# Key factors and bonus weights of a bidirectional recurrence: from GpSimd to slots on VectorE

## Time and profile before

| what | before |
|---|---|
| median of three runs | 4936.94 us (4932.56 to 4938.16) |
| profiled execution | 4941.37 us, span 4939.7 us |
| TensorE busy over the span | 4517.5 us, 91% |
| VectorE busy | 1397.8 us, 28% |
| GpSimd busy | 483.7 us, 10% |
| stretch 3753 to 3864 us (one pair, 111 us) | TensorE 93.98, VectorE 65.08, ScalarE 42.10, GpSimd 34.27 us |

### The profile page before, as it was taken

The page is one execution under the profiler, slowest core; times in us unless marked ns, Lnnn a source line. Parts: engine busy times, 40 slices in busy tenths (PEclk is TensorE's granted clock), DMA queues, the critical chain, the costliest instruction groups (busy, mean ns, idle before and its releaser), DMA issues. The chain is left out here.

```text
span 4939.7 us, 97581 instructions
## 1 busy us (share of the span) xinstructions
PE 4517.5 (91%) x42795; PEld 2440.7 (49%) x42795; DVE 1397.8 (28%) x3442; ACT 1157.1 (23%) x2435; POOL 483.7 (10%) x561
## 2 busy tenths in 40 slices
PE   8999999998999899897999997996888888779998
PEld 6776444444444344653434442444666666533343
DVE  1032110010001120643222225123556555532222
ACT  2132111002101221633212221023333334221111
POOL 0000000000000102101000000126322232000000
PEclk9999999999999999998999998997999999889999
DMA  3143212122222212533877773334000010039998
GB/s 135 68 154 130 68 51 73 68 85 71 78 75 81 61 50 62 171 109 135 301 288 288 285 282 134 101 104 142 23 29 29 31 34 10 13 123 409 408 407 343
DMA packets 256433, 680.55 MB, mean 138 GB/s; under 512 B 23600, under 2 KB 66464, under 8 KB 255760
## 3 DMA queue, kind: packets, MB, share of 16 engines
q1 hardware_dynamic: 234048, 608.24, 33.8%
q0 software_dynamic: 21968, 66.07, 4.5%
HBM read 644.76 MB, written 26.74 MB: 136 GB/s over the span
## 5 line engine op out<-in xcount | busy, mean ns | idle before, releaser
L2257 PE MATMUL bank<-ring,arena 128*128 128x512 f32 x2592 | 1124.7, 594 | 17.3 <-DVE arena L1989 11.3
L2257 PEld LDWEIGHTS bank<-ring,arena 128*128 128x128 f32 x2592 | 558.1, 217 | 560.3 <-issue 474.7
L2639 PE MATMUL bank<-ring,arena 128*64 128x512 f32 x2048 | 471.8, 600 | 12.0 <-DMA ring<-in_moe_w 8.4
L2257 PE MATMUL bank<-arena,ring 128*128 128x512 f32 x1024 | 443.1, 595 | 1.6 <-ACT arena L1217 0.9
L1926 DVE TENSOR_TENSOR arena<-arena,bank 128x512 f32<-128x512 f32 x300 | 187.2, 683 | 649.1 <-PE bank L2612 580.1
L2257 PEld LDWEIGHTS bank<-arena,ring 128*128 128x128 f32 x1024 | 195.2, 191 | 247.1 <-issue 244.9
L2639 PEld LDWEIGHTS bank<-ring,arena 128*64 128x64 f32 x2048 | 139.9, 137 | 315.7 <-issue 309.3
L2665 PE MATMUL bank<-ring,arena 128*64 128x512 f32 x1024 | 230.9, 596 | 1.6 <-ACT arena L1432 1.6
L2430 PE MATMUL bank<-ring,arena 128*128 128x512 f32 x512 | 219.9, 592 | 0.0
L1425 ACT ACTIVATE arena<-bank 64x512 f32<-64x512 f32 x64 | 37.7, 589 | 666.8 <-PE bank L2639 666.8
L2901 PE MATMUL bank<-arena 64*64 64x128 f32 x3840 | 159.5, 273 | 6.3 <-issue 4.8
(11 more groups left out here) (418 smaller groups left out, 5562.8 us busy)
## 6 DMA issues: line engine op xcount, KB each, us to landing
ring<-in_moe_w SPq DMA_DIRECT2D x768, 512.0 KB, 7.7
ring<-in_w_in SPq DMA_DIRECT2D x21, 2048.0 KB, 7.7
ring<-in_ada_w SPq DMA_DIRECT2D x12, 2048.0 KB, 8.0
ring<-in_ada_w SPq DMA_DIRECT2D x24, 1024.0 KB, 5.4
ring<-in_w_up SPq DMA_DIRECT2D x8, 2048.0 KB, 9.1
ring<-in_w_down SPq DMA_DIRECT2D x8, 2048.0 KB, 7.9
ring<-in_na_w_qkv SPq DMA_DIRECT2D x6, 2048.0 KB, 8.1
ring<-in_w_in SPq DMA_DIRECT2D x8, 1024.0 KB, 6.3
```

The costliest lines, as they stand in the source:

```text
L2257: ins = mm(ps[:, 0:ncol], lhs(k), rhs(k), start=(k == 0 and first), stop=(k == nk - 1))
L2639: ins = mm(ps, x_chosen[:, b, k, 0:CAP_L], w[x][:, n * W:(n + 1) * W], start=(k == 0), stop=(k == KD - 1))
```

```diff
-        def factors(p):
...
-            for z in range(2):
-                az, B, T = I[f"a{z}"], bh[p % 2][z], th[p % 2][z]
-                link(G.tensor_tensor(T, az, across(k_a, NT), ALU.mult))
-                G.tensor_tensor(B, kk, az, ALU.mult)
-                link(G.tensor_tensor(T, T, across(k_a, NT), ALU.subtract))
-                link(G.tensor_tensor(T, T, I["k"], ALU.mult))
-                G.tensor_tensor(T, T, I["k"], ALU.add).then_inc(sem("rw_factors"), 1)
-        def weigh_bonus(p):
...
-        factors(0)
         for p in range(RW_PAIRS):
-            weigh_bonus(p)
             if p + 2 < RW_PAIRS:
-                pool.wait_ge(sem("rw_bonus_weighed"), p + 1)
+                pool.wait_ge(sem("rw_bonus_ready"), p + 1)
                 pool.wait_ge(sem("rw_scaled"), rw_scaled(p, "R", 1))
+                pool.wait_ge(sem("rw_factors"), 2 * (p + 1))
                 full(pool, "rw_side", p, "sum_ex", 1)
                 load_early(p + 2)
-            if p + 1 < RW_PAIRS:
-                factors(p + 1)
...
-        def sum_bonus(p):
-
-            dve.wait_ge(sem("rw_bonus_weighed"), p + 1)
-            V.tensor_reduce(bonus[:, p % 2, :], heads(yd[0]), AX, ALU.add).then_inc(sem("rw_bonus_ready"), 1)
+        def factor_t(p, z):
...
+            early_landed(dve, p)
+            link(V.scalar_tensor_tensor(T, I[f"a{z}"], -1.0, over(k_a, NT), ALU.add, ALU.mult))
+            V.scalar_tensor_tensor(T, T, 1.0, I["k"], ALU.add, ALU.mult).then_inc(sem("rw_factors_t"), 1)
+        def factor_b(p, z):
...
+            V.tensor_tensor(bh[p % 2][z], kk, I[f"a{z}"], ALU.mult).then_inc(sem("rw_factors"), 1)
+        def weigh_bonus(p, part):
...
+            if part == 1:
+                early_landed(dve, p)
+                link(V.tensor_tensor(w, I["a0"][:, 0:LT], I["a1"][:, 0:LT], ALU.add))
+                link(V.scalar_tensor_tensor(w, w, -2.0, over(k_a, LT), ALU.add, ALU.mult))
+            else:
+                link(V.scalar_tensor_tensor(w, w, 2.0, I["k"][:, 0:LT], ALU.add, ALU.mult))
+                link(V.tensor_tensor(w, w, I["r"], ALU.mult))
+                link(V.tensor_tensor(w, w, over(r_k, LT), ALU.mult))
+                V.tensor_reduce(bonus[:, p % 2, :], heads(w), AX, ALU.add).then_inc(sem("rw_bonus_ready"), 1)
...
-            if (g, lv) == (0, 5):
-                sum_bonus(p)
...
             if p + 1 < RW_PAIRS:
+                if (g, lv) in ((0, 5), (1, 5)):
+                    factor_t(p + 1, g)
+                if (g, lv) in ((1, 2), (2, 2)):
+                    factor_b(p + 1, g - 1)
                 for kind, z in SCALE.get((g, lv), ()):
                     scale(p + 1, kind, z)
+                if (g, lv) in ((2, 4), (2, 5)):
+                    weigh_bonus(p + 1, lv - 3)
```

More of the change, by code:

```diff
@@ L2036, in scale @@
             if kind in "BT":
-                dve.wait_ge(sem("rw_factors"), 2 * p + z + 1)
+                dve.wait_ge(sem("rw_factors" if kind == "B" else "rw_factors_t"), 2 * p + z + 1)
             by = {"R": I["r"], "K": kk, "B": e_pos, "T": e_pos}[kind]
@@ L2045, in _ @@
         scaled = [0]
-        def sum_bonus(p):
-            dve.wait_ge(sem("rw_bonus_weighed"), p + 1)
-            V.tensor_reduce(bonus[:, p % 2, :], heads(yd[0]), AX, ALU.add).then_inc(sem("rw_bonus_ready"), 1)
+        def factor_t(p, z):
+            I, (_, k_a, *_) = pair(p)
+            T = th[p % 2][z]
+            if p >= 2:
+                full(dve, "rw_y", p - 2, RW_STEPS - 1, 1)
+            early_landed(dve, p)
+            link(V.scalar_tensor_tensor(T, I[f"a{z}"], -1.0, over(k_a, NT), ALU.add, ALU.mult))
+            V.scalar_tensor_tensor(T, T, 1.0, I["k"], ALU.add, ALU.mult).then_inc(sem("rw_factors_t"), 1)
+        def factor_b(p, z):
+            I, _ = pair(p)
+            if p >= 2:
+                full(dve, "rw_y", p - 2, RW_STEPS - 1, 1)
+            dve.wait_ge(sem("rw_keys_ready"), p + 1)
+            V.tensor_tensor(bh[p % 2][z], kk, I[f"a{z}"], ALU.mult).then_inc(sem("rw_factors"), 1)
+        def weigh_bonus(p, part):
+            I, (_, k_a, r_k, *_) = pair(p)
+            w = yd[0]
+            if part == 1:
[7 more added lines that the diff above has]
+                V.tensor_reduce(bonus[:, p % 2, :], heads(w), AX, ALU.add).then_inc(sem("rw_bonus_ready"), 1)
         def scan_u(p, i):
@@ L2175, in _ @@
             unit_keys(0, part)
+        for part in range(1, 3):
+            weigh_bonus(0, part)
+        for z in range(2):
+            factor_t(0, z)
+            factor_b(0, z)
         for kind, z in RW_SCALED:
```

## The result

The changed kernel took 4954.74 us (median of 6, 4948.49 to 4957.94) against 4936.98 us before: ratio 1.0033, 95% interval 1.0022 to 1.0043, so slower by 17.8 us. In a later session it took 4954.1 us against 4939.72 us: 1.0026 (1.0016 to 1.0037).

A forecast was written before the change was run, and what follows sets the result against it. Bound by a TensorE, ScalarE and VectorE chain of about 111 us per pair of heads; -0.3 -0.6 +1.95 and 0 to +1.0 gave +1 to +2 us in seven pairs, 7 to 14 us: 4947 us, range 4934 to 4960.

The forecast's parts named there:

- the first pair's preparation: Preparation of the first pair, outside the per-pair sum: predicted to stay about equal.
- T of direction 1 behind group 1: Two fused VectorE operations on the chain into the next group's start: a loss of 1.9 to 2.0 us.
- The bonus in level 4 of group 2: Last scaling falls from 1.45 to 0.95 us, 1.5 us of bonus follows: loss of 1.0, perhaps partly absorbed.
- Behind group 0: VectorE is the chain: bonus sum out, R and mask products shorter, 1.9 us of T in; gain 0.3 us.
- The first read-out sum: This VectorE operation falls from 1.32 us to 0.69: a gain of 0.6 us per pair.
- a rival: Freed SBUF gains about 4 us per pair, half on the chain, T hides: about 4927 us; faster by over 0.2%: 0.14.

## Why the prediction was right in direction and range, and where its sum was short

The main cause of the loss is the place of two pieces of VectorE work, not their amount. The changed kernel was 0.26 to 0.33% slower than before, 14 to 18 us. With T of direction 1 moved from the end of group 1 to a slot of group 0, and the bonus moved from level 4 of group 2 to the end of that group, the same work on the same engine took 4932.8 us, against 4954.1 us as changed and 4939.72 us before, in one session. Moving the bonus alone took 12 us off (4942.1 us), and moving T as well 9 us more.

The prediction added up four terms per pair to a loss of 7 to 14 us, called the first pair's preparation equal, and said 4947 us, in a range of 4934 to 4960; 4954.74 us was measured. Some words for what follows: TensorE, ScalarE and VectorE invert the blocks of a group level by level, two joins by VectorE end a level, two copies by VectorE end a group, and a first product starts the next.

1. T of direction 1 behind group 1 was predicted to cost its full 1.9 to 2.0 us. Right: second copy to group start went from 2.63 to 4.50 us, and back to 2.63 us with T moved. It counts in six pairs rather than seven, since the first pair has no read-out to fill that slot (3.43 us from first copy to group start before and after). 6 x 1.86 us is 11 us; moving it alone brought the ratio from 1.0026 or 1.0033 to 1.0012, 7 to 10 us.

2. The bonus in level 4 of group 2 was predicted to cost 0 to 1.0 us, partly absorbed by a wait of TensorE just behind. This term was mis-sized. In pairs 3 to 6 (the first is 0) the way from the start of that level's two joins to the first copy of level 5 went from 7.9 us before to 9.2 and 9.0 us in the two traces of the changed kernel, and was 7.8 and 7.7 us with the bonus moved: about 1.3 us per pair. In pairs 1 and 2 the kernel before took 11.6 and 12.5 us there, with a wait of TensorE of over 4 us beside a load; against the kernel before with its loads sent late the difference holds over pairs 1 to 6 (8.10 us against 9.52 and 9.35). Nothing absorbed it: the 4.29 us for which TensorE waited for issue before stood beside a pair's load (2.43 MB in the stretch 3850 to 3870 us), and the change sent that load out behind the bonus, at the next pair's start. In time, moving the bonus gave 12 us in one session, more than 6 or 7 times 1.3 us, and the traces show less still: from the first copy of level 5 to the next pair's first product the way grew, over seven pairs, from 43.1 and 42.2 us to 46.5 and 47.0 us when the bonus was moved. So that the bonus's place costs some 12 us is shown by the times; how, only in part. TensorE's waits for issue, which move with any reordering, were not tried apart.

3. Behind group 0, a gain of 0.3 us was predicted, with VectorE as the chain (the parts it named come to 0.5: 0.68 + 1.31 + 0.4 less 1.9 us). The size holds (first copy to group start 3.4 us before and after, the product block behind it 0.49 us shorter), the reading only in part: with T of direction 0 taken out too the way fell to 2.99 us, not by 1.9 us, because VectorE then waits for TensorE.

4. The first read-out sum was predicted to give 0.6 us. The operation did shrink (1.32 to 0.68 us in one pair), but the way between the two joins around it only by 0.2 us in the mean. Other places gave more than the sum had: group 1 up to its copies and group 2 up to the joins of level 4 together took 388 us over seven pairs before (389 with the loads sent late) and 375.5 and 375.7 us in the changed kernel, 1.8 us per pair less, the 0.49 us of item 3 included. That this is the shorter VectorE operations is likely, and was not tried apart.

5. The first pair's preparation was called equal. That holds: from the first operation on its keys to the first product it took 39.7 us before, and 42.2 and 39.1 us in the changed kernel's two traces.

So the direction came from the right mechanism, a slot that was already full. The sum was short because the bonus cost 12 us by the times where the second term allowed at most 7, while the gains were larger than the sum had them (0.9 us per pair, against 1.8 in groups 1 and 2 by the traces). That 7 to 14 us came so near to 14 to 18 us is thus in part luck. The prediction named a rival, in which the freed SBUF gives 2 us per pair on the chain while T hides, for about 4927 us (7 pairs of 2 us would be 4923). The gain is much like that of groups 1 and 2; T did not hide, and only when it and the bonus were moved was the kernel faster than before: ratio 0.9987 (0.9979 to 0.9996).

Two other causes were tried. Sending the loads of the kernel before as late as the changed kernel does took 4939.56 us, ratio 0.9998, so the later loads do not explain it. More VectorE work as such does not either, since the kernel with both moves has all of it.

The stretching of VectorE's operations by GpSimd shows in the traces: in the mean 1248 ns with GpSimd's products beside them and 686 ns without, for operations with two SBUF inputs, and 413 ns both ways with one input from PSUM. The Trainium skill, in its page "GPSIMD Engine Reference", section "Specifications", says that GpSimd's SBUF interfaces are shared with VectorE, with contention for VectorE instructions with two SBUF inputs. The traces agree.

## What to carry to other kernels

Work that moves to an engine of a latency-bound chain is priced by its slot: read from the trace how long the engine idles there and what it hands over next. Here 1.9 us of work behind a slot already full cost 1.86 us per pair, and the same operations in a slot with over 5 us of idle showed no cost. An operation put between a result and the engine that waits for it can cost more than its length: two bonus operations of 1.3 us together, put ahead of a result that TensorE waited for, cost about 1.3 us per pair on that way in the traces, and 12 us in all by the times, which is 1.7 us in each of seven pairs.

## What the runs showed of the hardware that was not expected

TensorE's granted clock fell in short stretches of about 4 us inside the recurrence. In the changed kernel it was 0.57 in the mean from 3976 to 3980 us, so mostly at 1.2 of the two levels of 1.2 and 2.4 GHz, some 2 us after a stretch of 3.2 us in which TensorE was busy for 1.49 us. In the kernel with both moves the stretch at this place was 2.3 us long, with 1.48 us of work, and the clock stayed at 1.00. There the work from the turn of the read-out to the last of the 80 matmuls that turn scaled inputs of the next pair took 4.11 us, and 5.35 us at the lower clock.

The Trainium skill ("TensorE: Matmul & The Clock Gate", "What's actually happening") says that a clock gate follows how busy TensorE has been; these rows are in keeping with it. They give no rule on length alone: before, 3962 to 3965 us held 1.69 us of work in 3.0 us and the clock stayed at 1.00.

The falls at this place are more frequent with the bonus in level 4. From the joins of level 4 in group 2 to the next pair's first product, in pairs 1 to 6, the clock fell in 17 of 24 places in the four traces with it there, and in 6 of 18 in the three traces with it moved. They do not by themselves explain the times: from the first product to the last copy the lost clock (one minus the granted clock, summed over time) was 14 us before, 17 with the loads sent late, 29 and 22 in the two traces of the changed kernel, 24 and 26 with the bonus moved, and 19 with both moves.
